# Uneven spacing of the sliding-window attention steps inside the projection stage of a hybrid attention layer

## The edit

The first ticks of the 32 steps are spaced unevenly. A step that begins at a tick from 2 to 41 of each 96-tick round (K, V, Q) is followed 13 ticks later, any other 10 ticks later; before, all were 11 apart. The first step still begins at tick 24. The last begins at tick 367 and before at 365, so its output store is issued at tick 390 and before at 388, of 396. Nothing that is computed, stored or loaded is added or left out.

```diff
     STEPS = T // P * KV
-    BEGIN = [24 + 11 * st for st in range(STEPS)]
+    BEGIN = [24]
+    while len(BEGIN) < STEPS:
+        BEGIN.append(BEGIN[-1] + (13 if 2 <= BEGIN[-1] % (3 * TICKS) < 42 else 10))
     LAST_SUM, FIRST_BLOCK, ARRIVE, CLEAR = 2, 8, 18, 20
```

## The computation

```python
# D_MODEL 1024, SEQ 2048 prompt frames, 32 sample frames, 8 heads of 64, 2 KV heads in the window group
z = rms_norm(x, norm_g) @ w_in          # -> sb_q, sb_k, sb_v, sb_gate, win_q, win_k, win_v, win_gate
win_q, win_k = rms_norm(win_q, q_norm_g), rms_norm(win_k, k_norm_g)
# window attention: a 64-frame chunk reads itself and the 128 frames before it
s = einsum('bnqhgd,bnkhd->bnhgqk', q, k) * HEAD_DIM ** -0.5 - slopes * dist
m = maximum(max(s), sink); p = exp(s - m); p = p / (sum(p) + exp(sink - m)); o = p @ v
# stick-breaking attention over all earlier frames (sb_q, sb_k, sb_v), in a later stage
y = x + concatenate([sb_o * silu(sb_gate), win_o * silu(win_gate)]) @ w_out
```

## Where the time went without the edit

| | before |
|---|---|
| median of 3 runs | 1422.21 us (1421.07 to 1425.15) |
| profiled execution | 1422.19 us, span 1420.4 us |
| PE busy over the span | 1358.3 us (96%) |
| DVE, ACT, POOL busy | 73%, 63%, 42% |
| granted PE clock | 0.996 |
| pair stage, in the trace | about 193 to 594 us |
| store `oT<-b_o_sum` between 575 and 600 us | 2.5 us from issue to landing (median of 2) |

### Profiler output for the unedited kernel

How to read it: one execution, slowest core, us unless ns; L and a number is a source line. 1 busy time by engine, 2 the same in 40 slices (tenths; PEclk the granted TensorE clock), 3 DMA queues, 4 the chain that set the end, 5 groups by cost and what they waited for, 6 DMA issues and landing times.

```text
span 1420.4 us, 23663 instructions
## 1 busy us (share of the span) xinstructions
PE 1358.3 (96%) x7794; PEld 1155.6 (81%) x7794; DVE 1032.8 (73%) x1468; ACT 896.0 (63%) x1975; POOL 596.4 (42%) x540
## 2 busy tenths in 40 slices
PE   6999999999999999998999999999999999999988
PEld 5788877888888888888878998777888887788767
DVE  4667776676786676454787778888878998888941
ACT  6643444555555455335777777777777888788831
POOL 4120011101102003234577565776565786665842
PEclk9999999999999999999999999999999999999999
DMA  8126765646555555587789866655765655445644
GB/s 285 40 98 230 276 219 170 175 131 164 160 161 153 149 153 157 164 266 215 218 255 256 243 163 183 205 175 172 221 178 160 200 167 154 139 124 153 190 122 119
DMA packets 267536, 254.39 MB, mean 179 GB/s; under 512 B 22448, under 2 KB 198184, under 8 KB 266648
## 3 DMA queue, kind: packets, MB, share of 16 engines
q1 hardware_dynamic: 267416, 252.88, 60.0%
HBM read 165.84 MB, written 87.16 MB: 178 GB/s over the span
## 4 chain that ended last, share of the span: by engine, by line
PE 47%; issue 2%; DMA 2%; POOL 2%; DVE 2%; SPq 2%; ACT 1%; POOLq 0%; DVEq 0%; ACTq 0%
PE c_turn L2209 8%; PE bank L2242 7%; PE bank L2243 7%; PE bank L2244 7%; PE c_o L2222 4%; PE c_score L2197 4%; PE c_score L2198 4%; PE c_o L2223 4%; PE bank L2257 1%; DMA gateT<-c_part 1%; POOL c_weight L2016 1%; PE c_score L2200 1%; DVE f_kept L2126 1%; DMA c_o_in<-oT 1%; SPq L1473 0%
## 5 line engine op out<-in xcount | busy, mean ns | idle before, releaser
L2016 POOL TENSOR_TENSOR c_weight<-cache_k_rows,f_kept 128x512 f32<-128x512 f32 (+2 forms) x320 | 307.2, 978 | 143.3 <-PE c_turn L2209 121.7
L104 PE MATMUL bank<-XH,w_w_hi 128*128 128x512 f32 (+1 forms) x736 | 277.0, 376 | 2.1 <-POOL w_w_lo L76 1.5
L2126 DVE TENSOR_TENSOR_SCAN f_kept<-f_keep,f_kept,c_score 128x513 f32<-128x513 f32 x192 | 245.4, 1278 | 26.8 <-ACT cache_k_rows L2046 15.1
L106 PE MATMUL bank<-XH,w_w_lo 128*128 128x512 f32 (+1 forms) x736 | 258.6, 351 | 0.0
L105 PE MATMUL bank<-XL,w_w_hi 128*128 128x512 f32 (+1 forms) x736 | 257.9, 350 | 0.0
L2054 ACT ACTIVATE c_w_hi<-c_turn 128x512 fp32r<-128x512 f32 (+1 forms) x320 | 171.7, 537 | 123.8 <-PE c_turn L2209 121.5
L2134 DVE TENSOR_TENSOR c_w_lo<-c_turn,c_w_hi 128x512 fp32r<-128x512 f32 (+1 forms) x320 | 191.6, 599 | 60.9 <-ACT c_w_hi L2054 58.5
L2043 ACT ACTIVATE f_keep<-c_score 128x512 f32<-128x512 f32 (+2 forms) x320 | 170.6, 533 | 13.0 <-PE c_score L2200 6.8
L2046 ACT ACTIVATE cache_k_rows<-c_score 128x512 f32<-128x512 f32 (+2 forms) x320 | 173.0, 541 | 0.2 <-POOL c_weight L2016 0.2
L2209 PE MATMUL c_turn<-ident,c_weight 128*128 128x128 f32 x1088 | 171.6, 273 | 0.1
L2209 PEld LDWEIGHTS c_turn<-ident,c_weight 128*128 128x128 f32 x1088 | 134.2, 140 | 29.8 <-DVE c_w_lo L2134 1.3
(11 more groups left out here) (263 smaller groups left out, 2966.2 us busy)
## 6 DMA issues: line engine op xcount, KB each, us to landing
f_k<-k_parts SPq DMA_DIRECT2D x80, 256.0 KB, 3.9
f_v<-v_parts SPq DMA_DIRECT2D x80, 256.0 KB, 2.7
w_w_raw<-in_w_in SPq DMA_DIRECT2D x34, 512.0 KB, 4.5
f_q<-q_parts SPq DMA_DIRECT2D x64, 256.0 KB, 4.9
v_parts<-b_vpart SPq DMA_DIRECT2D x16, 512.0 KB, 3.5
c_gate_in<-gateT SPq DMA_DIRECT2D x32, 256.0 KB, 3.5
c_o_in<-oT SPq DMA_DIRECT2D x32, 256.0 KB, 4.1
f_w_raw<-in_w_out SPq DMA_DIRECT2D x16, 512.0 KB, 4.6
```

Of the source, the lines that this page charges most:

```text
L104: pe.matmul(out, w.hi[n][:, dt, :], xh, start=(dt == 0), stop=False)
L106: last = pe.matmul(out, w.lo[n][:, dt, :], xh, start=False, stop=(dt == DT - 1))
L2016: pool.tensor_tensor(weight[:, u.number % 2, j, 0:n], take[:, j, 0:n], kept[:, j, 1:n + 1], ALU.mult).then_inc(weighted, 1)
L2126: dve.tensor_tensor_scan(kept[:, j, down], keep[:, c % 2, down], score[c % 2][:, 0:1].to_broadcast([P, n]), above, ALU.mult, ALU.bypass).t ...
```

## Timing with the edit

Run time went up by 0.84%.

The changed kernel takes 1435.28 us (median of 4 runs, 1432.28 to 1437.09) against 1422.86 us (4 runs, 1421.07 to 1425.15): a ratio of 1.0084 with a 95% interval of 1.006 to 1.0108, 12.4 us slower. The profiled execution took 1434.32 us with a span of 1432.5 us. All of it arises in the pair stage. The six loads for the second block of queries and keys begin at 205.07 us (before: 204.39), and TensorE starts the next stage at 608.63 us (before: 594.04), so the stage grew by 13.9 us. From there to the end it is 823.9 us, before 826.4 us; in that part the kernel before has one stretch with a lower granted clock (0.67 from 650 to 655 us, about 1.7 us by that share) and the changed kernel none.

The account below looks back on a forecast made before the run. TensorE was taken to bound the pair stage, so only its gaps could be won back: 3 - 1 - 1 = 1 us gained, so about 1421 us, with a range of 1416.5 to 1425.

Parts of the forecast that it names:

- the chain: V and Q chunks, steps 10 ticks apart: output, v load and next step's copies come closer together, charged 1 us of new waits.
- VectorE's queue: Before the matmuls with v: 6.3 us of unnamed waits taken as late copies of transposed probabilities, delayed by K's work on VectorE.
- the 3 us: K chunks: wider spacing recovers two thirds of TensorE's shortfall of 2.25 and 2.13 us, about 3 us gained.
- The stage's end: End of the pair stage: last store two ticks later pushes the meeting of engines by up to 1.5 us, charged 1 us.
- The strongest way to end slower: Gaps before matmuls with v come from where transposes fall: nothing recovered, new 2 to 3 us gaps, 1.5 us seam, about 1426 us.

## Looking back

### Why the prediction was wrong

**What decided the outcome.** The change was forecast to gain about 1 us and cost 12.4 us (1435.28 against 1422.86 us). The main cause is that the loads of the v blocks came too late for the window-attention steps that begin 10 ticks apart. TensorE's waits for them rose from 1.5 us in one place to 12.0 us in 8. With a third buffer for v, so that each block is loaded two steps earlier and nothing else about the spacing changes, the waits are 0 and the kernel takes 1426.65 us (ratio to the kernel before 1.0035, 1.002 to 1.0049).

**The step that failed.** The prediction named the chain (a step's output, its v load and the next step's copies "come closer together") and charged it 1 us of new waits, less than the single 1.5 us wait that it had seen. The waits for v grew by 10.5 us, so the term was mis-sized about tenfold. Its yardstick was of another kind: the single wait before, at 463.13 us, came behind a load that took 5.8 us to land, not behind one that was issued too late. The chain had to be set against its deadline. Before, in one block (matmul at 384.34 us), the load was issued 2.40 us after the step's last matmul, takes 2.5 us to land (median), and v was needed 6.69 us after that matmul: 1.8 us to spare. In a block of the changed kernel with 10 ticks between steps (matmul at 372.27 us) the load was issued 4.04 us after it and v was needed 4.96 us after: 1.73 us less room and 1.64 us more chain, and a wait of 1.50 us. All eight blocks that waited look alike: issued 3.6 to 4.1 us after the matmul, needed 4.9 to 5.5 us after it.

**Why one tick of spacing took 3.4 us of slack.** The change was read as moving times; it also turned orders around. Every phase of a step lies at a fixed tick from its beginning, so 11 ticks put the beginning of step s+2 into the very tick in which step s ends (22), and the code emits the end first there. With 10 ticks the beginning comes two ticks ahead of the end, on TensorE, on VectorE and on the engine that issues the DMAs. In that block TensorE did the eight score matmuls (0.94 us) ahead of the last matmuls with v instead of behind them, so they no longer fill the room before v is needed. VectorE had a maximum of the next step (1.22 us) and two small operations in its queue, so the output's sum began 0.7 us after its input was ready. The DMA-issuing engine was busy until 375.61 us with the six loads of a block's queries and keys, 0.59 to 0.81 us each, 0.9 us beyond the sum's end. The Trainium skill, "TensorE: Matmul & The Clock Gate", section "Architectural detail: the array is 16× 32×32, not 1× 128×128", says that VectorE's queue is strictly first in, first out; the trace agrees, with the sum starting at 374.04 us behind work that it doesn't depend on, though its input was done at 373.30 us.

**The check within the changed kernel.** Nine steps that have a v load behind them are followed 10 ticks later, and behind eight of these TensorE waited. In the ninth (begin at 189) the step after the next begins 23 ticks later, so the order is the old one; its load came 2.42 us after the last matmul, v was needed 6.28 us after, and nothing waited. With even spacing and only the block's loads put ahead of the output store and the v load, the waits for v were 27.2 us and the kernel took 1452.98 us. Moving the block loads behind v in the changed kernel didn't repair it: 7.0 us of waits for v, 14.0 us for keys, and 1446.43 us. Order and distance both count.

**K chunks: VectorE's queue was right, the 3 us were not there.** The prediction took the unnamed waits before the matmuls with v (6.3 us) for late copies of the probabilities in VectorE's queue, crowded by the K chunks' own work, and let wider spacing recover 3 us. That these copies are late in that queue is borne out: in the kernel before, VectorE's rows are unbroken from 406.60 us, and the copy that the matmul needs ends at 415.48 us, 0.1 us before the matmul starts after a wait of 1.66 us. But the queue starts with an operation on 128x4 elements that takes 2.39 us, beside one of GpSimd, where it takes 0.15 us otherwise. So 2.2 us of the "busy" time is VectorE held up, and not its load. Timeline of the kernel before (start us, us, engine, line, operation):

```profile
406.58 2.40 POOL L76 TENSOR_TENSOR w_w_lo<-w_w_raw,w_w_hi 128x1024 fp32r<-128x1024 f32 x1 [30.01 <-ACT w_w_hi L71]
406.60 2.39 DVE L1129 TENSOR_TENSOR b_denom<-b_total,b_sink_e 128x4 f32<-128x4 f32 x1
...
412.66 1.22 DVE L1119 TENSOR_REDUCE b_neg_max<-b_prob 128x4 f32<-128x1024 f32 x1
...
414.19 0.69 DVE L1104 COPY b_rows<-b_turned 128x512 f32<-128x512 f32 x1
414.80 0.68 DVE L1138 TENSOR_TENSOR b_pt_lo<-b_pt,b_pt_hi 128x512 fp32r<-128x512 f32 x1
```

The unnamed waits fell to 3.8 us in the changed kernel, but that isn't the gain that was forecast. With the third buffer, where no wait for v hides a late copy, they are 5.5 us, 0.8 us less than before; and with even spacing and late loads of v they fell to 3.0 us without any change of the spacing. Of the two long ones in K chunks before (1.66 us at 415.58 us and 1.81 us at 520.72 us) the first is down to 0.3 us with the third buffer and the second is 2.3 us at 513.12 us, again behind the same small operation, held up for 2.39 us beside GpSimd at 508.55 us. That the holding up makes these gaps is read from the rows; no run isolates it.

**The stage's end: right in the row.** TensorE's idle time at the meeting of the engines rose by 1.5 us (0.65 to 2.17) where 1 us was charged. Moving the last step alone in the even kernel gave the same 2.16 us, but 4.8 us in the median; pulling it back in the changed kernel brought the idle time to 0.7 us and no gain that could be measured; in that profile an earlier wait, at 228 us, was 1.8 us longer. Its worth in the total stays open.

**What the prediction left out.** TensorE waited once for the keys' load, 2.9 us: its six issues started at 351.70 us, behind the output store, the v load and two other stores. And the granted clock fell after one of the waits for v, which cost about 1.7 us. From the stage's waits alone (11.0 us before, 22.6 us after, counted from 226 us to the meeting) comes 11.6 us; with the clock 13.3 us, and the stage grew by 13.9 us.

**The strongest way to end slower** was seen in outline (hardly anything won back, new gaps, about 1426 us), with 2 to 3 us for the gaps in place of the 10.5 us by which the waits for v grew. It had them follow from where the transposes fall; they followed from the loads.

**What stays open.** With the waits for v gone, 5.2 us remain. By the mean granted clock of its runs, 0.9932 against 0.9965, some 4.7 us (0.0033 x 1425) is clock. The profile of that run shows where: about 1.7 us each behind the wait for the keys (3.2 us), the wait for a copy (2.32 us at 513.12 us) and the meeting (2.15 us), where the kernel before has no fall between 215 and 645 us. The waits themselves, counted from 226 us to the meeting, are 2.2 us longer than before: 1.5 us more at the meeting, 3.2 us for the keys and 0.9 us at 228 us, less 1.5 us for v, 0.8 us unnamed and 0.9 us for named copies. These parts were not isolated one by one, and they add up to more than the 5.2 us.

### What to carry to other kernels

In a schedule by fixed offsets, a change of spacing is a change of order wherever two offsets lie close together: list which pairs swap, on every engine and on the one that issues the DMAs, before pricing anything. Price each load that is issued late on purpose as a deadline (last use of the buffer, issue, landing, next use); a chain with less than 2 us to spare is a limit although its wait is nearly absent from the profile. Where the deadline can't move, one more buffer takes the load off the chain. And before work is moved away from a busy engine, look for operations in its rows that take far longer than others of their kind: that is time held up, which a change of spacing may only move elsewhere, as it did here.

### What the runs showed of the hardware

The granted clock of TensorE fell for some microseconds after some waits of 1.8 to 4.2 us, and each fall added to them. Stretches of the changed kernel (from:to in us, length, busy us and count of PE, PEld, DVE, ACT and POOL, granted clock, DMA share, GB/s):

```profile
395.00:400.00 5.00, 3.67 (x30) 3.45 (x28) 3.00 (x7) 3.71 (x14) 0.00 (x0) 1.00 0.98 230
400.00:405.00 5.00, 3.90 (x18) 3.76 (x19) 2.13 (x4) 0.60 (x1) 0.00 (x0) 0.69 0.33 121
405.00:410.00 5.00, 5.00 (x32) 4.47 (x31) 3.55 (x9) 1.66 (x4) 0.00 (x0) 0.97 0.02 3
```

TensorE waited 2.43 us until 401.10 us. From 402 to 405 us the granted clock was 0.50, the lower of its two levels (1.2 GHz), and TensorE's 272-column matmuls followed each other every 0.23 us there, 0.12 to 0.13 us from 406.1 us on. By the shares, the fall cost (1 - 0.69) x 5 = 1.6 us and 0.1 us more in the next stretch. A wait of 2.88 us that ended at 359.00 us had no such fall behind it (1.00 throughout), while in the run with the block loads ahead of v one of 1.84 us had (0.66 from 260 to 265 us). After 215 us of the pair stage that run lost 10.2 us in this way (the shares below 1 in its 5 us stretches, summed), the kernel before none.

VectorE was held up beside GpSimd. In the changed kernel its multiplication of the probabilities took 3.45 us at 378.69 us, beside GpSimd's subtraction, where it takes 1.22 us in the median (start us, us, engine, line, operation):

```profile
378.67 2.39 POOL L76 TENSOR_TENSOR w_w_lo<-w_w_raw,w_w_hi 128x1024 fp32r<-128x1024 f32 x1 [10.91 <-ACT w_w_hi L71]
378.69 3.45 DVE L1135 TENSOR_TENSOR b_prob<-b_prob,b_inv 128x1024 f32<-128x1024 f32 x1
```

By the Trainium skill, "SBUF — State Buffer", section "SBUF: two separate sides", the two engines share a port and the loser waits in full rather than at half speed; this row agrees, since GpSimd's 2.39 us and 1.1 us more make up the 3.45 us. A long one like this occurs once in the pair stage before (441.06 us) and twice after (345.15 and 378.69 us).
